# Issuing the second expert matrix between the halves of the first, and the biases from ScalarE's queue

**Profile.** The page is one execution under the profiler, slowest core; times in us unless marked ns, Lnnn a source line. Parts: engine busy times, 40 slices in busy tenths (PEclk is TensorE's granted clock), DMA queues, the critical chain, the costliest instruction groups (busy, mean ns, idle before and its releaser), DMA issues.

```text
span 1448.6 us, 32951 instructions
## 1 busy us (share of the span) xinstructions
PE 1384.5 (96%) x13669; PEld 807.8 (56%) x13669; DVE 529.9 (37%) x1332; ACT 226.8 (16%) x452; POOL 344.1 (24%) x486
## 2 busy tenths in 40 slices
PE   7999989898799999999999999999999999999993
PEld 3444545555378665466464675655664666766452
DVE  2052454324443333333443333333344333333344
ACT  2053243424000100000000010000000001000002
POOL 1000000023323332222222333222222233322222
PEclk9999999999799999999999999999999999999997
DMA  8310000582999999999999999999999999999833
GB/s 313 109 62 26 11 17 0 203 342 76 348 401 418 415 409 404 393 402 407 392 399 399 398 407 401 400 398 398 400 389 399 405 401 400 399 409 406 325 137 124
DMA packets 62470, 454.04 MB, mean 313 GB/s; under 512 B 15443, under 2 KB 24471, under 8 KB 37868
## 3 DMA queue, kind: packets, MB, share of 16 engines
q1 hardware_dynamic: 41324, 432.31, 72.7%
q0 software_dynamic: 19760, 17.60, 5.8%
q10 hardware_dynamic: 1360, 3.78, 0.8%
HBM read 443.75 MB, written 19.05 MB: 319 GB/s over the span
## 4 chain that ended last, share of the span: by engine, by line
PE 92%; DVE 3%; issue 2%; ACT 1%; DMA 1%; POOL 1%; ACTq 0%; DVEq 0%; POOLq 0%
PE bank L804 46%; PE bank L811 25%; PE bank L548 6%; PE bank L541 6%; PE bank L711 4%; PE bank L639 1%; PE bank L590 1%; ACT mem L976 1%; PE bank L678 1%; PE bank L685 1%; PE bank L725 0%; PE bank L664 0%; PE bank L612 0%; DVE mem L1549 0%; DMA mem<-in_gla_g 0%
## 5 line engine op out<-in xcount | busy, mean ns | idle before, releaser
L804 PE MATMUL bank<-mem 128*32 128x512 f32 x6144 | 679.7, 594 | 10.1 <-DVE mem L1465 9.8
L804 PEld LDWEIGHTS bank<-mem 128*32 128x32 f32 x6144 | 365.7, 110 | 301.9 <-issue 173.1
L811 PE MATMUL bank<-mem 128*32 128x256 f32 x6144 | 386.1, 380 | 7.9
L811 PEld LDWEIGHTS bank<-mem 128*32 128x32 f32 x6144 | 267.7, 110 | 126.8 <-issue 65.1
L1511 DVE TENSOR_TENSOR mem<-bank,mem 128x512 f32<-128x512 f32 x96 | 63.6, 662 | 452.8 <-PE bank L804 452.8
L963 POOL DMA_INDIRECT sum_d<-mem x96 | 152.9, 1592 | 17.9 <-issue 17.9
L1147 ACT ACTIVATE mem<-mem 128x256 f32<-128x256 f32 x96 | 45.1, 469 | 662.1 <-DVE mem L1512 662.1
L951 POOL COPY mem<-mem 128x3 f32 x32 | 6.8, 212 | 533.5 <-issue 533.5
L901 POOL DMA_INDIRECT mem<-hn_d,mem x102 | 106.2, 1041 | 32.5 <-issue 32.4
L1535 DVE TENSOR_TENSOR mem<-bank,mem 128x256 f32<-128x256 f32 x96 | 40.3, 420 | 186.6 <-remote 167.5
L1153 ACT ACTIVATE mem<-mem 128x256 f32<-128x256 f32 x96 | 48.7, 508 | 311.1 <-DVE mem L1535 271.6
(11 more groups left out here) (202 smaller groups left out, 703.2 us busy)
## 6 DMA issues: line engine op xcount, KB each, us to landing
mem<-in_w SPq DMA_DIRECT2D x192, 2048.0 KB, 10.8
mem<-in_w_in SPq DMA_DIRECT2D x6, 2048.0 KB, 12.9
mem<-in_w_out SPq DMA_DIRECT2D x1, 4096.0 KB, 15.8
mem<-rel_d ACTq DMA_DIRECT2D x8, 448.0 KB, 5.4
mem<-in_x SPq DMA_DIRECT2D x4, 512.0 KB, 5.0
hn_d<-mem SPq DMA_DIRECT2D x4, 512.0 KB, 15.6
sum_d<-mem SPq DMA_DIRECT2D x4, 512.0 KB
mem<-sum_d SPq DMA_DIRECT2D x4, 512.0 KB, 4.7
```

Of the source, the lines that this page charges most:

```text
L804: m = pe.matmul(bank[r][GR * j:GR * (j + 1), :], XT[:, r, k, :], W1[q][:, k, 512 * j:512 * (j + 1)], start=k == 0, stop=k == NK - 1)
L811: m = pe.matmul(bank[3 + r][GR * j:GR * (j + 1), 0:256], ATT[:, r, 2 * f2 + c, :], W2[:, 2 * f2 + c, 256 * j:256 * (j + 1)], start=f2 == 0 ...
```

**Starting point.**

| what | value |
|---|---|
| time, median of 3 runs | 1454.14 us (1450.07 to 1454.98) |
| the profiled execution's own time | 1450.36 us |
| its span | 1448.6 us |
| TensorE matmuls busy | 1384.5 us (96%) |
| TensorE weight loads busy | 807.8 us (56%) |
| VectorE / ScalarE / GpSimd busy | 529.9 / 226.8 / 344.1 us |
| SyncE's load queue, share of 16 DMA engines | 432.31 MB, 72.7% |
| read and written in device memory | 443.75 MB and 19.05 MB |
| chain of waits: TensorE, line 804 / line 811 | 46% / 25% of the span |

**Computes.**

```python
x = x + jnp.concatenate([a, g], axis=-1) @ w_out
# mixture of experts, h = rmsnorm(x)
logits = (xf @ router_w + router_b).astype(jnp.float32)
topv, topi = lax.top_k(logits, TOP_K)          # 4 of 32
gates = jax.nn.softmax(topv, axis=-1)
...
def expert_block(args):                        # w1[e]: 1024 x 2048, w2[e]: 1024 x 1024
    xb, e = args
    hh = xb @ w1[e] + b1[e]
    x_glu = jnp.minimum(hh[..., ::2], 7.0)
    x_lin = jnp.clip(hh[..., 1::2], -7.0, 7.0)
    act = x_glu * jax.nn.sigmoid(1.702 * x_glu) * (x_lin + 1.0)
    return act @ w2[e] + b2[e]
...
out = zeros.at[buf_tok].add(y * buf_gate[:, None])
x = x + out
y = rmsnorm_final(x)
```

**Change tried.** The first four blocks of the loop are unrolled in SyncE's program, with the old order of loads and fixed addresses. From the fifth block on, SyncE issues the first two pieces of the next-but-one W1, then both pieces of the next W2, and then the last two pieces of that W1, with no wait of their own, since W2's wait lies behind theirs. The biases leave SyncE's program: ScalarE issues them in its own queue at the start of each block. The programs of TensorE, VectorE and GpSimd stay as they are.

```diff
+    EARLY = 2
...
-        def static_w1(q, k):
+        def static_w1(q, k, e):
             sp.dma_start(W1[q][:, 2 * k:2 * k + 2, :],
-                         w1[q].rearrange("(p k) n -> p k n", k=NK)[:, 2 * k:2 * k + 2, :]).then_inc(s_w1[q][k], 16)
+                         w1[e].rearrange("(p k) n -> p k n", k=NK)[:, 2 * k:2 * k + 2, :]).then_inc(s_w1[q][k], 16)
+
+        def static_w2(f, e):
+            sp.dma_start(W2[:, 4 * f:4 * f + 4, :],
+                         w2[e].rearrange("(p f) n -> p f n", f=NF)[:, 4 * f:4 * f + 4, :]).then_inc(s_w2[f], 16)
...
-        with sp.Fori(0, pairs) as i:
+
+        for b in range(2 * EARLY):
+            q = b % 2
+            for k in range(NK // 2):
+                sp.wait_ge(s_used, USES * b + k + 1)
+                static_w1(q, k, b + 2)
+            for f in range(2):
+                sp.wait_ge(s_used, USES * b + NK // 2 + f + 1)
+                static_w2(f, b + 1)
+
+        with sp.Fori(EARLY, pairs) as i:
             for q in range(2):
                 e1 = sp.value_load(EMAP[0:1, bass.ds(2 * i + (q + 1), 1)], min_val=0, max_val=E - 1)
-                sp.wait_ge(s_b1p, 2 * i + (q + 1))
-                load_b1(e1)
-                sp.wait_ge(s_b2p, 2 * i + (q + 1))
-                load_b2(e1)
                 e2 = sp.value_load(EMAP[0:1, bass.ds(2 * i + (q + 2), 1)], min_val=0, max_val=E - 1)
-                for k in range(NK // 2):
-
+                for k in range(NK // 4):
                     sp.wait_ge(s_used, 2 * USES * i + (USES * q + k + 1))
                     load_w1(q, k, e2)
                 for f in range(2):
                     sp.wait_ge(s_used, 2 * USES * i + (USES * q + NK // 2 + f + 1))
                     load_w2(f, e1)
+                for k in range(NK // 4, NK // 2):
+                    load_w1(q, k, e2)
...
         act.wait_ge(s_emap, 1)
+        act.wait_ge(s_cmap, 1)
         blocks = act.value_load(EMAP[0:1, N_BLOCKS:N_BLOCKS + 1], min_val=E, max_val=E + 2 * HALF)
         with act.Fori(0, blocks) as g:
+            following = act.value_load(EMAP[0:1, bass.ds(g + 1, 1)], min_val=0, max_val=E - 1)
+            act.wait_ge(s_b1p, g + 1)
+            act.dma_start(B1Q[::GR, :], b1[bass.ds(following, 1), :].rearrange("e (j n) -> (e j) n", j=NJ)).then_inc(s_b1, 16)
+            act.wait_ge(s_b2p, g + 1)
+            act.dma_start(B2Q[::GR, :], b2[bass.ds(following, 1), :].rearrange("e (j n) -> (e j) n", j=NJ)).then_inc(s_b2, 16)
```

More of the change, by code:

```diff
@@ L416, in _ @@
         sp.dma_start(WO, w_out.rearrange("(k p) n -> p k n", p=P)).then_inc(s_wo, 16)
-        def static_w1(q, k):
+        def static_w1(q, k, e):
             sp.dma_start(W1[q][:, 2 * k:2 * k + 2, :],
-                         w1[q].rearrange("(p k) n -> p k n", k=NK)[:, 2 * k:2 * k + 2, :]).then_inc(s_w1[q][k], 16)
+                         w1[e].rearrange("(p k) n -> p k n", k=NK)[:, 2 * k:2 * k + 2, :]).then_inc(s_w1[q][k], 16)
+        def static_w2(f, e):
+            sp.dma_start(W2[:, 4 * f:4 * f + 4, :],
+                         w2[e].rearrange("(p f) n -> p f n", f=NF)[:, 4 * f:4 * f + 4, :]).then_inc(s_w2[f], 16)
         wait_full(sp, ("pv", NP - 1))
         for k in range(NK // 2):
-            static_w1(0, k)
-        static_w1(1, 0)
+            static_w1(0, k, 0)
+        static_w1(1, 0, 1)
         wait_full(sp, ("gT", HG - 1))
-        static_w1(1, 1)
+        static_w1(1, 1, 1)
         sp.wait_ge(s_tz, 16)
@@ L438, in _ @@
         for f in range(2):
-            sp.dma_start(W2[:, 4 * f:4 * f + 4, :],
-                         w2[0].rearrange("(p f) n -> p f n", f=NF)[:, 4 * f:4 * f + 4, :]).then_inc(s_w2[f], 16)
+            static_w2(f, 0)
         sp.wait_ge(s_gath, 16 * NG)
-        static_w1(1, 3)
+        static_w1(1, 3, 1)
         wait_empty(sp, ("rep",))
         sp.wait_ge(s_pay, NT)
-        static_w1(1, 2)
+        static_w1(1, 2, 1)
         sp.wait_ge(s_emap, 1)
@@ L450, in _ @@
         pairs = sp.value_load(EMAP[0:1, N_PAIRS:N_PAIRS + 1], min_val=E // 2 - 1, max_val=E // 2 - 1 + HALF)
[L452 to L456, removed]
         def load_w1(q, k, e):
@@ L492, in _ @@
             load_w2(f, e1)
[L493 to L496, removed]
         sp.dma_start(FG, bass.AP(final_g.tensor, 0, [[0, P], [1, D]])).then_inc(s_fg, 16)
```

**Effect.** Run time stayed within half a per cent, up by 0.21%.

| what | before | after |
|---|---|---|
| time, median of 36 runs each | 1453.75 us (1449.44 to 1456.45) | 1456.69 us (1453.56 to 1460.36) |
| ratio, 95% interval | | 1.0021 (1.0015 to 1.0027) |
| the profiled execution's own time | 1450.36 us | 1457.41 us |
| its span | 1448.6 us | 1455.6 us |

The change costs 0.2%: little, but more than the uncertainty. The two profiled executions lie 7 us apart, more than the 2.9 us of the medians, so what is read from this pair of traces is too large by a factor of about 2.4. The profiled execution of before was one of its quickest (1449.44 to 1456.45).

The account below looks back on a forecast made before the run. The prediction took TensorE's unaltered instructions, not weight loads, to set the blocks' time. From 1453.75 us before, 28 blocks x 0 and perhaps 2 us at the start gave 1452 us, between 1422 and 1470.

Parts of the forecast that it names:

- the likeliest class: Whole kernel: a time within 0.3% of the kernel before, given chance 0.43.
- no moved load ends a wait: In the 32 expert blocks, no moved load ends a TensorE wait; W2 matmuls had 7.9 us idle ahead in all.
- the 2 us aren't weight traffic: W2 stage: the 1.9 us a block lost without idle time was not put down to weight traffic.
- the strongest rival: W2 stage starved by full DMA engines: up to 1.2 us back in each of 28 blocks, about 1420 us; faster, chance 0.33.
- 28 blocks x 0, perhaps 2 us at the start, where the static loads are issued earlier: Path to the end: nothing removed or added in 28 blocks, perhaps 2 us at the start from earlier static loads.
- The slower rival: DMA engines run dry in the long pause between W1's halves: 0.5 us a block, 1468 us; slower, chance 0.24.

**Why the prediction was wrong, and where it was right.**

**Outcome.** 1452 us was forecast, as no change; 1456.7 was measured, 0.21% slower than before (95%: 0.15 to 0.27%). The time lies in the range of 1422 to 1470 and in the likeliest class, within 0.3%, but on the other side of before.

**Main cause.** There was no gain, because none of the moved loads ended a wait of TensorE, before or after. A block is TensorE's own time, 20.6 us of W1 and 10.4 us of W2, and about 2 us that TensorE loses in the W2 stage while GpSimd issues its indirect DMAs (the gather and the first scatter). With the gather held back until that stage had ended, the kernel before took 1421.03 us instead of 1453.75, and the stage fell to 10.36 us in the first blocks. The change's cost goes with that loss: in the two traces its gather starts on average 6.46 us into the W2 stage instead of 6.80, so more of GpSimd's issue falls into it, and the stage takes 12.42 us instead of 12.15. W1's stage gives 0.12 of that back, and 0.15 us a block remains; with 2.8 us in the first five blocks that is the difference of the two traces. Most of the 0.15 us comes from nine blocks in which the kernel before has a late gather, 7.07 us into the stage in the mean: they took 32.66 us from one W2 stage to the next, its other 16 blocks (of blocks 5 to 29) 33.00, and the 25 of the changed kernel, none of them with a late gather, 33.03. With the gather equally early, the two orders of loads cost nearly the same. And a later gather makes the changed kernel quicker: with four useless GpSimd operations ahead of it, the gather starts at 7.38 us, and that kernel takes 0.9965 of the time before, with the new order of loads in place. The price per us is less sure: there 0.92 us gave back 0.21 us a block (33.03 to 32.82), by which 0.34 us would account for 0.08 of the 0.15, an estimate from one trace of each.

**Right: no moved load ends a wait.** The prediction took this from the idle time ahead of the W2 matmuls, 7.9 us in the whole run. After the change it is 10.0 us, no load is named as the releaser, and W2 still lands some 10 us ahead of its stage (by about 618.5 us, for a stage that began at 628.3), as its pieces take 10.1 us from issue to landing; it is W1's that now take 19.6 us instead of 11.0.

**Right: the 2 us aren't weight traffic.** The prediction read that from the last block, where the stage took 12.40 us in a stretch in which the DMA engines were busy for 0.35. The reading was better than its number: over that stage itself they were busy for 0.01 and moved 0 GB/s. With the gather held back, the stage took 10.36 us while weights came in at 427 GB/s. So the strongest rival, a starved W2 stage and 1420 us, was wrong in its mechanism. It is a coincidence that holding the gather gives about its time.

**The step that failed: "28 blocks x 0, perhaps 2 us at the start, where the static loads are issued earlier".** The prediction saw that 1.9 us a block were lost without idle time and that weights didn't cause it, but it didn't ask what did. It went on as if a loss of unknown cause would stay as it was, because no TensorE instruction was altered. The loss depends on when GpSimd works, and the change moved that. The 28 blocks x 0 were 26 blocks x 0.15 us in the profiled pair, and the start lost 2.8 us instead of gaining 2: in the second block the gather fell 7.0 us into the W2 stage instead of 8.7, and the stage took 2.4 us more. The medians show 2.9 us in all, less than half of the traces' 7.0.

**The slower rival had the wrong mechanism.** It let the DMA engines run dry between the halves, 0.5 us a block. The page's rates do show a dip where the order switches, 288 GB/s in one slice of 36 us, and TensorE didn't wait in it. Later the engines do run low between the halves, 0.31 busy from 601 to 603 us, and TensorE kept its full rate there.

**Which half of the change.** The new order without the biases' move cost 0.22% (0.11 to 0.32%), as much as the whole. The biases' move alone gave 1.0010 (0.9998 to 1.0021), from which nothing can be said, though in its trace the gather started early as well (6.54 us) and a block took 33.01 us.

**Open: why the gather starts earlier.** VectorE releases it. In the traces, VectorE's steps of the activation run slower in some blocks: line 1515 of before takes 0.43 us as a rule, and over 0.46 in the mean of a block's three in nine of the 32 blocks (0.55 in the one below), in which the gather comes 6.8 us into the stage or later. After the change this is so in one block. The order of loads alone doesn't set it: it was two blocks with the biases' move alone, four with the new order alone, and nine with the change and the four added GpSimd operations. The page before and then the page after, that step of VectorE (busy, mean ns, idle before):
```profile
L1515 DVE SCALAR_TENSOR_TENSOR mem<-mem 128x256 f32<-128x256 f32 x96 | 43.3, 452 | 12.1
```
```profile
L1522 DVE SCALAR_TENSOR_TENSOR mem<-mem 128x256 f32<-128x256 f32 x96 | 41.2, 429 | 12.0
```

A block of before with slow steps, by its timeline:
```profile
822.72 0.55 DVE L1515 SCALAR_TENSOR_TENSOR mem<-mem 128x256 f32<-128x256 f32 x1
822.80 10.77 PE L811 MATMUL bank<-mem 128*32 128x256 f32 x191
...
830.32 1.08 POOL L901 DMA_INDIRECT mem<-hn_d,mem  x1 [0.34 <-issue]
```

Here the gather comes 7.5 us into the stage, and the stage takes 10.4 us (the next began at 833.20). Between these two traces quicker VectorE steps go with the slower kernel. What slows VectorE in those blocks wasn't found, nor why the new order should change it; there is one profile of each kernel, and that of before was one of its quickest executions (1450.36 us, median 1453.75). Nor does any run show which resource TensorE lacks while GpSimd issues, or why the loss is smaller in W1's stage. And with the gather tied to the fourth of the W2 stage's six products, the old order took 1428.29 us and the new one 1429.78: by those times alone a price of the order's own, up to the whole 0.2%, isn't excluded.

**What to carry to other kernels.**

When a stage is longer than its work and shows no idle time, find what runs beside it before you write zero into the sum: a loss of unknown cause moves with whatever moves its cause. Here one wait that took GpSimd's gather out of the W2 stage was worth 2.3%, ten times the whole effect of reordering the loads. And a new order of loads was worth something here only where loads ended waits: the change cost 0.2% in the kernel bound by TensorE, and gave 5.6 us (1421.03 to 1415.43) once the gather was held and the DMA engines were the limit. Compare blocks within one trace, too: the nine blocks with a late gather told more than the means of the two kernels.

**What the runs showed of the hardware.**

TensorE starts fewer instructions while GpSimd issues indirect DMAs, although no wait for another engine shows: in W2's stage 18.5 matmuls of 128x256 per us at first, and about 7 during the last gather and the first scatter, in bursts of five every 0.72 us. It does so with nothing being transferred (0 GB/s in the last block's W2 stage) and with VectorE idle. W1's stage, which asks for only 9.3 per us (192 in 20.6 us), lost about 1 us a block where the gather began 8.2 us into the W2 stage and ran over into it, and nothing in the first blocks of the kernel whose gather began in the W1 stage (20.6 us). Why the second case costs nothing is open.

GpSimd's three gather instructions took 1.09, 1.02 and 1.00 us in the second block of before, where the DMA engines were busy for 0.99 at 420 GB/s (437 to 442 us), and 1.08, 1.02 and 1.00 us in its last block, where they were busy for 0.01. The Trainium skill, "Perfetto Trace Analysis", section "DMA Instruction — SWDGE (GPSIMD)", says that such a record ends when the descriptors have been generated, not when the data has moved; the trace agrees, with these equal lengths.

A 0.19 us operation put ahead of GpSimd's first indirect DMA delayed it by 0.03 us (0.84 us instead of 0.81 from the gather's first operation on, in the traces), as the idle time before that instruction shrank from 0.35 us to 0.25; five such operations in place of one delayed it by 0.37 us.

The core's DMA engines carried 413 to 415 GB/s over stretches of 100 us when they were the limit. The Trainium skill, "DMA: Bandwidth & Descriptors", section "Specifications", gives 435 GB/s as the ceiling of the fabric; over these stretches the runs stayed 5% below it.
